# A two-layer diffusion backbone on eight cores: where the sums of each layer norm are completed

### What is the reference?

```
def post_norm_residual(x, out, gate, g, b):      # x, out: tokens x 1024
    z = ALPHA * x + gate * out
    mu = mean(z); var = mean((z - mu)**2)        # over the 1024 channels
    return (z - mu) * rsqrt(var + EPS) * g + b

layer 0: mixer = Fourier mixing || attention, then the feed-forward block
layer 1: mixer = gated three-tap convolution, then the feed-forward block
ffn(h) = (silu(g) * a) @ w_down,  a, g = split(conv3(h @ w_up))
```

### What does the change do?

VectorE adds chunk 7 to `zacc` and the square of chunk 7 to `sacc`, in f32, and writes the two totals as bf16. ScalarE squares chunk 7 into an ordinary `zsq` buffer and makes no bf16 copies. TensorE multiplies only the two totals by `onesD`. The totals lie in the bytes that held the bf16 copies of chunk 7.

```diff
-    zab, sab = [conv[3].bitcast(BF16)[:, i * T:(i + 1) * T] for i in range(2)]
-    zb7, zsq7 = [conv[1].bitcast(BF16)[:, i * T:(i + 1) * T] for i in range(2)]
+    zab, sab = [conv[1].bitcast(BF16)[:, i * T:(i + 1) * T] for i in range(2)]
...
             for t in range(0, n, 512):
-                mm(s1[:, t:t + 512], onesD, zab[:, t:t + 512], start=True, stop=False)
-            pe.wait_ge("zb7", l, h, which, b)
-            for t in range(0, n, 512):
-                mm(s1[:, t:t + 512], onesD, zb7[:, t:t + 512], start=False, stop=True)
-            pe.wait_ge("zsq", l, h, which, b, 7)
-            for t in range(0, n, 512):
-                mm(s2[:, t:t + 512], onesD, zsq7[:, t:t + 512], start=True, stop=False)
+                mm(s1[:, t:t + 512], onesD, zab[:, t:t + 512], start=True, stop=True)
             pe.wait_ge("sab", l, h, which, b)
             for t in range(0, n, 512):
-                ins = mm(s2[:, t:t + 512], onesD, sab[:, t:t + 512], start=False, stop=True)
+                ins = mm(s2[:, t:t + 512], onesD, sab[:, t:t + 512], start=True, stop=True)
...
-            if d < 7:
-                act.wait_ge("z", *K, d)
-                if d > 1:
-                    act.wait_ge("sacc", *K, max(d - 2, 1))
-                activate(zsq[d % 2][:, 0:n], src, AF.Square).then_inc(*C.inc("act_done", "zsq", *K, d))
-                return
-            act.wait_ge("zacc", *K, 6)
-            act.wait_ge("sacc", *K, 5)
-            activate(zab[:, 0:n], zacc[:, 0:n], AF.Copy).then_inc(*C.inc("act_done", "zab", *K))
-            act.wait_ge("z", *K, 7)
-            activate(zb7[:, 0:n], src, AF.Copy).then_inc(*C.inc("act_done", "zb7", *K))
-            activate(zsq7[:, 0:n], src, AF.Square).then_inc(*C.inc("act_done", "zsq", *K, 7))
-            act.wait_ge("sacc", *K, 6)
-            activate(sab[:, 0:n], sacc[:, 0:n], AF.Copy).then_inc(*C.inc("act_done", "sab", *K))
+            act.wait_ge("z", *K, d)
+            if d > 1:
+                act.wait_ge("sacc", *K, max(d - 2, 1))
+            activate(zsq[d % 2][:, 0:n], src, AF.Square).then_inc(*C.inc("act_done", "zsq", *K, d))
...
+        def total_sums(l, h, which, b, t0, n):
+
+            K = (l, h, which, b)
+            dve.wait_ge("z", *K, 7)
+            dve.wait_ge("zacc", *K, 6)
+            dve.wait_ge("zsq", *K, 6)
+            tt(zab[:, 0:n], zacc[:, 0:n], xs_[h][:, 7, t0:t0 + n], ALU.add).then_inc(*C.inc("dve_done", "zab", *K))
+            dve.wait_ge("zsq", *K, 7)
+            dve.wait_ge("sacc", *K, 6)
+            tt(sab[:, 0:n], sacc[:, 0:n], zsq[1][:, 0:n], ALU.add).then_inc(*C.inc("dve_done", "sab", *K))
...
+                    if d == 7:
+                        total_sums(l, h, which, b, t0, n)
                     for _ in range(4 if d == 0 else 3):
                         step(norm)
```

### Where does the old version spend its time?

The page is one execution under the profiler, slowest core; times in us unless marked ns, Lnnn a source line. Parts: engine busy times, 40 slices in busy tenths (PEclk is TensorE's granted clock), DMA queues, the critical chain, the costliest instruction groups (busy, mean ns, idle before and its releaser), DMA issues.

```text
span 1569.7 us, 21873 instructions; the slowest of 8 cores (1565.4 to 1569.7 us)
## 1 busy us (share of the span) xinstructions
PE 1435.2 (91%) x8176; PEld 675.1 (43%) x8176; DVE 1026.0 (65%) x1050; ACT 677.1 (43%) x750; POOL 483.1 (31%) x379
## 2 busy tenths in 40 slices
PE   0578887889999999999999999999999999999994
PEld 0235543554444444444444444444444444444442
DVE  0126874545777777899722776876999524999546
ACT  0234456995444433555412333334555414444324
POOL 1013713001444623344422004004344322444431
PEclk9989998999999999999999999999999999999997
DMA  9974525757444543444544425424444533555692
GB/s 184 224 164 91 102 54 101 122 102 175 75 74 81 89 79 61 68 81 71 103 76 81 74 41 101 73 46 73 72 81 71 104 67 54 108 117 116 109 170 106
DMA packets 39766, 150.77 MB, mean 96 GB/s; under 512 B 5360, under 2 KB 7920, under 8 KB 39408
## 3 DMA queue, kind: packets, MB, share of 16 engines
q0 software_dynamic: 29584, 124.14, 46.3%
q1 hardware_dynamic: 10080, 25.24, 5.1%
HBM read 264.05 MB, written 9.44 MB: 174 GB/s over the span
## 4 chain that ended last, share of the span: by engine, by line
PE 76%; DVE 8%; ACT 7%; issue 3%; DMA 3%; SPq 2%; DVEq 0%; ACTq 0%
PE psall L345 76%; ACT x L695 4%; DMA x<-xT 3%; ACT convr L695 3%; SPq L1453 2%; DVE convr L943 2%; DVE x L943 1%; DVE convr L946 1%; DVE actr L943 1%; DVE convr L1052 1%; ACT rstd L695 1%; DVE rstd L946 0%; DVE convr L952 0%; DVE x L946 0%; DVE rstd L949 0%
## 5 line engine op out<-in xcount | busy, mean ns | idle before, releaser
L345 PE MATMUL psall<-h,slot 128*128 128x512 bf16 x3840 | 833.9, 380 | 4.7 <-DVE convr L943 2.9
L345 PEld LDWEIGHTS psall<-h,slot 128*128 128x128 bf16 x3840 | 375.4, 98 | 460.6 <-issue 11.1
L946 DVE SCALAR_TENSOR_TENSOR convr<-psall,vec,convr 128x1023 f32<-128x1023 f32 (+1 forms) x352 | 447.8, 1280 | 77.4 <-ACT convr L695 58.1
L345 PE MATMUL psall<-actr,slot 128*128 128x512 bf16 x1664 | 360.8, 379 | 3.7 <-DVE actr L943 3.7
L695 ACT ACTIVATE convr<-psall,vec 128x1024 f32<-128x1024 f32 x176 | 196.2, 1115 | 297.7 <-POOL actr L1356 175.4
L345 PEld LDWEIGHTS psall<-actr,slot 128*128 128x128 bf16 x1664 | 162.7, 98 | 200.5 <-issue 4.7
L1356 POOL TENSOR_TENSOR actr<-convr 128x1024 bf16<-128x1024 f32 x88 | 208.5, 2370 | 9.4 <-ACT convr L695 5.8
L946 DVE SCALAR_TENSOR_TENSOR x<-psall,dv,x 128x1024 f32<-128x1024 f32 (+1 forms) x72 | 83.7, 1164 | 186.7 <-PE psall L345 186.7
L695 ACT ACTIVATE convr<-x 128x1024 f32<-128x1024 f32 (+3 forms) x81 | 76.9, 961 | 278.0 <-DVE x L946 264.9
L1347 POOL DMA_DIRECT2D slot<-w_up x88 | 50.9, 578 | 393.8 <-PE psall L345 373.3
L943 DVE TENSOR_TENSOR x<-x,rstd 128x1024 f32<-128x1024 f32 (+1 forms) x144 | 168.2, 1174 | 3.9
(11 more groups left out here) (76 smaller groups left out, 672.8 us busy)
## 6 DMA issues: line engine op xcount, KB each, us to landing
slot<-w_up POOLq DMA_DIRECT2D x88, 512.0 KB, 5.1
slot<-w_down POOLq DMA_DIRECT2D x40, 704.0 KB, 7.0
slot<-w_ada POOLq DMA_DIRECT2D x32, 768.0 KB, 9.2
x<-xT SPq DMA_DIRECT2D x24, 512.0 KB, 28.8
slot<-w_conv POOLq DMA_DIRECT2D x16, 768.0 KB, 7.5
slot<-w_out POOLq DMA_DIRECT2D x16, 512.0 KB, 5.1
yT<-x SPq DMA_DIRECT2D x8, 512.0 KB, 2.6
yT<-x SPq DMA_DIRECT2D x16, 256.0 KB, 2.1
```

What stands on the lines that cost most here:

```text
L345: return pe.e.matmul(*a, **k)
L946: return dve.e.scalar_tensor_tensor(out=out, in0=in0, scalar=scalar, in1=in1, op0=op0, op1=op1)
```

### How fast was the old version?

| what | value |
|---|---|
| median time of the runs | 1572.3 us (lowest 1570.91) |
| span of the profiled execution, slowest core | 1569.7 us |
| spans of the eight cores | 1565.4 to 1569.7 us |
| TensorE busy (8176 matmuls) | 1435.2 us, 91% |
| VectorE busy | 1026.0 us, 65% |
| ScalarE busy | 677.1 us, 43% |
| GpSimd busy | 483.1 us, 31% |
| chain that ended last | TensorE 76%, VectorE 8%, ScalarE 7% |

### What happened to the run time?

Run time stayed within half a per cent, down by 0.22%.

The changed kernel took 1568.7 us (median of 10 runs) against 1572.26 us for the kernel before on the same chip: 0.9978 of its time, 95% interval 0.9969 to 0.9988. It is 3.6 us faster, where 6.3 us were forecast.

What follows compares the result with a forecast made beforehand. TensorE was taken as the bound: 32 removed matmuls worth 6.9 us, at most 8.2, about 0.3 us at the tail, one norm's share perhaps hidden by attention. Sum 6 to 7 us: 1566 us, range 1560.5 to 1571.

Steps and rivals of the forecast that it cites:

- the price of a matmul: Statistics matmuls on TensorE: 0.217 us for one of 512 columns, so the 32 removed are worth 6.9 us, at most 8.2.
- What leaves that queue is gained: TensorE's queue: work removed from it shortens the kernel in full, unless the norm's own chain sets the end nearby.
- the two ends of the layer 1 mixers: Two norms where the chain leaves TensorE: about 0.8 to 1 us gained at each, what the removed matmuls count there.
- The comparison of 3 us of ScalarE with 2.45 us of VectorE: Layer 1 mixer ends: ScalarE's copy, square, copy (about 3 us) give way to two VectorE adds (2.45 us).
- The tail: Last 512 tokens: two adds of 0.69 us replace copy, square and copy of about 0.6 us each, gaining 0.3 us or so.
- The first norm: Norm at the attention stage: attention may hide one norm's share of the gain.
- VectorE's 20 us of adds: VectorE gains seven pairs of 1.23 us and two of 0.69 us, 20 us in all, where it waits anyway.
- The strongest way to the other side: VectorE stalls on ScalarE's last square; statistics and all eight variances come 2.5 us later, TensorE waiting: about 1585 us.

### Why was the prediction right in direction and about half right in size?

The prediction was 1566 us, between 1560.5 and 1571; the kernel took 1568.7 us. The direction was right, and so was the price of a matmul, but the gain was 3.6 us where 6.3 us were forecast. Below, z is the norm's input, of which VectorE makes the last of eight chunks just before the sums, and the totals are the two tensors that TensorE sums over the partitions.

**The main cause.** Half of the statistics matmuls are gone, and at five of the nine sums, the third to the seventh norm, a new wait of TensorE for VectorE's second total gives back about half of what they took, or more; at the first norm and the last block TensorE waited for ScalarE before and waits for VectorE now, and little is gained. In the kernel before, TensorE came to the sums 1.90 us after the last chunk of z and ran eight matmuls without a pause; the last ended 3.79 us after z. With four, it wants the second total at 2.33 us, but VectorE makes the two totals one after the other, 1.22 and 1.23 us, and the second ends at 2.61 us and is used at 2.75. The last matmul ends at 3.34 us. Of 0.87 us removed, 0.45 us remains at four of these norms and 0.25 us at the sixth. With the wait taken away (matmuls on constant tiles, the adds still made) the stretch was 2.93 us, which is the full 0.87 us, and the kernel took 1563.84 us, 4.3 us less than the changed kernel once the two sessions are set against the kernel before.

**"What leaves that queue is gained": this step failed.** The prediction excepted only the two ends of the layer 1 mixers, where the norm's own chain sets the end, and counted the removed matmuls in full there too. The rule holds where the operands have long been ready: at the second norm, whose sums stand behind a longer group of matmuls, the stretch went from 9.76 to 8.90 us, and at the first block of the last from 4.75 to 4.32 us, all of what was removed. It does not hold elsewhere. At all five norms from the third to the seventh TensorE also stops for the variance, 0.27 to 0.43 us in the kernel before and 0.27 to 0.53 us in the changed one on core 3, so the norm's own chain sets the end at each. Two matmuls put ahead of the wait for the second total cost nothing (1567.89 us), and the same two behind it brought the kernel to 1572.21 us. Over the nine sums, 3.48 us (39.52 to 36.04) were gained, close to the measured 3.6 us.

**The comparison of 3 us of ScalarE with 2.45 us of VectorE was the wrong comparison.** It set one chain's length against another's, and concluded that the shorter one leaves all of the removed matmuls as gain. What counts is when TensorE asks. Before, the last operand was asked for at 3.20 us and was there at 3.05; ScalarE's copy, square and copy were hidden behind the first six matmuls. After, the operand is asked for at 2.33 and is there at 2.61. The chain became 0.44 us shorter, and the moment at which it is needed moved ahead by 0.87 us. At the ends of the two layer 1 mixers, for which 0.8 to 1 us each were forecast, the stretch to the last statistics matmul became 0.45 and 0.25 us shorter, and TensorE resumed after the variance 0.44 and 0.15 us earlier (7.51 to 7.07 us and 7.67 to 7.52 us after z, medians over the cores).

**The tail.** Forecast 0.3 us; the last sum ended 2.16 us after z instead of 2.28, and the kernel 21.34 us after it instead of 21.49. There nothing stands ahead of the sums in TensorE's queue, and three operations of ScalarE that followed each other closely were replaced by two adds in line.

**The first norm.** The forecast took one norm's share as perhaps hidden by attention. The sums there hardly ended earlier: 3.78 us after z before, 3.76 after (medians), and 1.51 with constants in place of the totals. Two things hold them up, the totals and the clock. TensorE waits for both totals, and on five of the eight cores the granted clock falls to 0.50, the 1.2 GHz level, 2.0 to 2.8 us after z and so ahead of or at the second pair of matmuls; in the kernel before it fell 6.0 to 7.5 us after z, when the sums were done. On core 3 TensorE had idled 1.00 us for the first total and 0.61 us for the second. Its second pair, and below it that of core 0, where the clock fell later (start us, us, engine, operation, count), then core 3's clock as the last number but two (stretch us, length, busy us of each engine, clock, DMA share, GB/s):

```profile
251.01 1.01 PE L344 MATMUL psall<-convr,cbfs 128*128 128x512 bf16 x2 [0.61 <-DVE convr L926]
249.94 0.59 PE L344 MATMUL psall<-convr,cbfs 128*128 128x512 bf16 x2 [0.61 <-DVE convr L926]
249.00:250.20 1.20, 0.40 (x2) 0.13 (x2) 1.20 (x2) 1.20 (x2) 0.07 (x1) 1.00 0.00 0
250.30:252.00 1.70, 1.08 (x3) 0.14 (x2) 0.56 (x1) 0.17 (x1) 0.00 (x0) 0.50 0.44 58
```

The three cores with the later fall end the sums 3.34 us after z, the five others 3.76. Whether attention hides any of it stays open: from the last chunk of z of the first norm to that of the second the cores take 296.5 to 298.4 us before and 295.4 to 298.4 us after.

**VectorE's 20 us of adds cost next to nothing by themselves.** This was forecast, and the traces bear it out nearly: from TensorE's resumption after a variance to the last chunk of z of the next norm, the feed-forward stretches kept 222.56 and 184.05 us to within 0.01 us, and the two mixer stretches of layer 1 went from 108.71 and 109.11 us to 109.35 and 108.77 us, 0.3 us more together; why the two moved apart, no run shows. With one of the two adds undone (the square's sums again by ScalarE's copies and four matmuls) the kernel took 1568.25 us, the same as the changed one.

**The strongest way to the other side** was that VectorE stalls on ScalarE's last square and everything behind comes 2.5 us later, for about 1585 us. That stall did not come: the square (1.06 us) runs beside the first add and is done at 1316.36, before that add ends at 1316.55. The totals do come late, but because VectorE makes two of them in line, and by 0.42 us after TensorE could use them.

**The granted clock** was no part of it from the second norm's z to the last block's: there it is 1.00, the 2.4 GHz level, on all eight cores in both traces, and 3840 equal matmuls were busy for 833.9 us before and 833.4 us after. At the first norm it was, as told above.

### What carries over to other kernels?

When matmuls are taken out of a queue that is full, look at what the next operand in it waits for: the engine reaches that operand earlier by what was removed, and a producer that was just hidden becomes a wait. Compare the time at which an operand is asked for with the time at which it is delivered, both counted from the event that they share; two chain lengths alone don't tell it. A cheap test is to put the same extra work once ahead of the suspected wait and once behind it: here it cost nothing ahead of the wait and 4.1 us behind it, by the medians.

### What did the runs show of the hardware that was not expected?

The sixth norm gained 0.25 us and not 0.45 us because VectorE's first add took 1.49 us there instead of 1.22 us. On core 3 of the changed kernel (timeline; start us, us, engine), GpSimd was at its last add of the squares, from 1083.30 to 1085.65:

```profile
1083.30 2.35 POOL L1404 TENSOR_TENSOR convr<-convr 128x1024 f32<-128x1024 f32 x1 [1.37 <-ACT convr L688]
1085.24 1.49 DVE L926 TENSOR_TENSOR convr<-convr,x 128x1024 bf16<-128x1024 f32 x1 [0.17 <-DVE x L929]
1086.66 1.21 DVE L926 TENSOR_TENSOR convr<-convr 128x1024 bf16<-128x1024 f32 x1
```

The two overlap by 0.41 us and VectorE's add is 0.27 us longer; the next add, beside no GpSimd work, took 1.21 us. Which of the two pays depends on which came second. Earlier in the same trace, at another norm, one VectorE add overlaps first with a GpSimd add that had begun before it and then with one that begins after it:

```profile
530.91 2.36 POOL L1404 TENSOR_TENSOR convr<-convr 128x1024 f32<-128x1024 f32 x1 [1.36 <-ACT convr L688]
532.60 1.76 DVE L926 TENSOR_TENSOR convr<-convr,x 128x1024 f32<-128x1024 f32 x1
533.86 2.71 POOL L1404 TENSOR_TENSOR convr<-convr 128x1024 f32<-128x1024 f32 x1
```

VectorE's add is 0.53 us longer than 1.23 us, where it came second for 0.67 us, and GpSimd's second add is 0.36 us longer than 2.35 us, where it came second for 0.50 us. In each of these three overlaps the second instruction grew by the overlap less 0.14 us. That 0.14 us is a constant of the recorded spans here; what it is, no run shows.

The Trainium skill, "SBUF — State Buffer", section "Who interferes with whom", says that a VectorE instruction with two SBUF inputs contends with a GpSimd instruction that reads SBUF. The trace agrees (1.49 us against 1.22 us). Of VectorE's two-port modes the same section says that the engine that issues first holds the shared ports for its whole instruction and that the other is blocked fully and not slowed. These adds behave like that but for the 0.14 us (0.27 us of 0.41, 0.53 of 0.67).
